# A 2 MB store moves from GpSimd's queue in the middle of a kernel to SyncE's queue behind the last load

## The chip, the cores and the metric

The kernel runs on all 8 cores of one Trainium2 chip (trn2), every core with its own copy of the weights to stream. The metric is the device time in microseconds (us) of the slowest core. A span is the time from a core's first instruction to its last in a profiled execution; the timed runs lie some 32 us above the longest span.

## The reference, cut to what matters

One inference step of a decoder of two layers, for a prompt of 16 + 256 tokens and for 8 sample sequences of 8 tokens each. Layer 0 mixes tokens by an mLSTM with a matrix memory, layer 1 by causal pooling; each is followed by a gated feed-forward with a causal convolution of width 3, and a last RMSNorm gives y. Besides y the step returns new states. The one that matters here is the matrix memory of the sample sequences, 4 heads of 256 x 512 numbers per sequence:

```python
wk = w_k[..., None] * k
C_new = decay_prev[..., None, None] * C + jnp.einsum('bhsk,bhsv->bhkv', wk, v)
```

Per sequence that is 4 x 256 x 512 x 4 bytes = 2 MB. Each core handles one of the 8 sample sequences, and so returns 2 MB of new memory; nothing else in the step reads it.

## The kernel before, in words

Each core holds a window of 56 prompt tokens and the 8 tokens of its sample sequence, and applies all the layers' weights to them. The weights come as a list of `N_CHUNKS` chunks, most of them [128, 2048] floats (1 MB), through a ring of `SLOTS` = 9 slots and some further slots that take over the space of tiles no longer needed. SyncE's queue issues every load of the list in order (L327 to L367); it waits on `chunk_used` until TensorE has used the chunk that was in the slot before. TensorE takes the chunks in the same order (`wide`, L385, for most of them).

The stages in order: keys, queries and gates; weighing the tokens; values; the gates of the output; the output matrix of the mixer (chunks from `OUT0`); the first feed-forward (chunks from `FFN0`: five blocks of 16 up-projection chunks, 8 tail chunks, 43 down-projection chunks); the pooling layer (4 chunks); the second feed-forward; the last norm.

The old sample memory is loaded into the tile `c_st` (traced as c_state) ahead of the output gates. In the first block of the first feed-forward, TensorE makes the update of each of its 8 parts (`new_state`, L681), and VectorE adds it to the decayed memory (`new_states`, L1216) and counts `cn_ready` up to 8. GpSimd's queue stores the results: it waits for `m_ready`, then for `cn_ready`, and issues the store of the memory (L1304); behind it on the same queue stand the stores of `c_prompt` (256 KB) and of two small normalisers (L1307 to L1310), and six loads that wait for the last chunk of the mixer (L1312 to L1317: gain rows, pooling bands, old pooling rows; TensorE asks for them in the fourth block of the first feed-forward). After that GpSimd copies the last gate columns of each unit of the feed-forwards (`ends`), and VectorE reuses a buffer once that is done.

At the end SyncE's queue stands at two waits for the two halves of y, issues a store for each (L370), and then waits for all stores: `y_stored`, `stored` (8 stores of GpSimd's queue) and `conv_stored`. The work between the last chunk and y is short: squares of each half (L822), a sum over the two halves (L402), root and reciprocal (L826, L996), and one scaling of each half (L981, L1293).

Of the kernel before, what the change touches and what calls it, by code (L numbers as in the profile page):

```python
# [35 lines left out]
H, DK, DV = 4, 256, 512  # L36
# [79 lines left out]
def chunk_source(c):  # L116

    if c < FFN0:
        return "mix", c, CHUNK
    up = UP_G * KT  # L120
    for i, first in enumerate((FFN0, FFN1)):
        if first + up <= c < first + up + N_TAIL:
            return "tails", i * N_TAIL + c - first - up, 4 * TAIL
    before = sum(N_TAIL for first in (FFN0, FFN1) if c >= first + up + N_TAIL)
    return "weights", c - FFN0 - before, CHUNK


def used_before(c):

    return c + 1 - sum(k <= c for k in K_AT)  # L130
# [32 lines left out]
def program(nc, I, O):  # L163
    with ExitStack() as ctx:
        def sb(name, shape, dt=F32, scope=ctx):
            return scope.enter_context(nc.sbuf_tensor(name, shape, dt))

        def sem(name):
            return ctx.enter_context(nc.semaphore(name))
# [15 lines left out]
        c_st = sb("c_state", [P, H, 2, DV])  # L185

        def stages(*plans):

            out = []
            for plan in plans:  # L190
                with ExitStack() as scope:
                    out.append([sb(name, shape, dt, scope) for name, shape, dt in plan])
            need = max(sum(int(np.prod(s[1:])) * 4 for _, s, _ in plan) for plan in plans)
            sb(f"held_for_{plans[0][0][0]}", [P, (need + 31) // 32 * 8])
            return out
# [7 lines left out]
             ("gain_rows", [P, D], F32), ("conv_end", [P, FT, 4], F32), ("past_T", [P, 8, 2, NS], F32), ("bands_r", [P, 2 * TW], F32)])  # L203
        states = [("wk_sample", [P, 2, DK], F32), ("cp_out", [P, DV], F32), ("blend", [P, H, TW], F32)]
        (w_hi, w_lo), (*_, early0), (wk_win, cp_out, blend, gsb, E, taps) = stages(
            [("w_high", [P, 2, 1024], F32R), ("w_low", [P, 2, 1024], F32R)],
            [(f"{name}_place", shape, dt) for name, shape, dt in states] + [("early_slot0", [P, CHUNK], F32)],
# [95 lines left out]
        cn_mm, cn_ready, cp_ready, n_ready = sem("c_new_mm"), sem("c_new_ready"), sem("cp_ready"), sem("n_ready")  # L303
# [2 lines left out]
        past_mm, band_ready, g_done = sem("past_mm"), sem("band_ready"), sem("g_done")  # L306
        m_ready = sem("m_ready")
        u_ready, pool_mm, y_ready = sem("u_ready"), sem("pool_mm"), [sem("y_ready_scalar"), sem("y_ready_vector")]
        stored, conv_stored, y_stored = sem("stored"), sem("conv_stored"), sem("y_stored")

        block = ctx.enter_context(nc.Block())

# [6 lines left out]
        @block.sync  # L319
        def _(sp):  # L320
            sp.dma_start(par_a[:, :], I["par_a"]).then_inc(in_a, 16)
            for n in range(4):
                sp.dma_start(xa[:, n], I["x_all"].rearrange("p (q i d) -> p q i d", q=4, i=NKT)[:, n]).then_inc(in_xa[n], 16)
                if n == 1:

                    sp.dma_start(slots[0][:, 0:FOLD], I["mix"][0][:, 0:FOLD]).then_inc(first_landed, 16)  # L326
            for c in range(N_CHUNKS):  # L327
                if c == 1:
                    sp.dma_start(wg.rearrange("p k n -> p (k n)"), I["w_gate"]).then_inc(in_g, 16)
                if c == 4:  # L330
                    sp.dma_start(x[:, :], I["x_win"]).then_inc(in_x, 16)
                if c == 6:
                    sp.dma_start(par_b[:, :], I["par_b"]).then_inc(in_b, 16)
                    sp.dma_start(par_r[:, 0:NCR], I["par_r"]).then_inc(in_b, 16)
                    sp.dma_start(par_s, I["par_s"]).then_inc(in_b, 16)
                if c == O_AT[0]:

                    sp.wait_ge(ra_sqrt, 1)
                    sp.dma_start(c_st[:, :, :, :].rearrange("p h k v -> p (h k v)"), I["state_c"]).then_inc(in_c, 16)
                slot, old, _ = SLOT[c]  # L340

                if old in K_AT:
                    sp.wait_ge(lo_done, 2 * (K_AT.index(old) + 1))
                elif old is not None:
                    sp.wait_ge(chunk_used, used_before(old))
                elif slot >= SLOTS:
                    place = FURTHER[slot - SLOTS]
                    sp.wait_ge(k_used, HALVES)
                    if place == "keys":
                        sp.wait_ge(s_mm, 2)  # L350
                        sp.wait_ge(own_mm, 1)
                        sp.wait_ge(win_keys_mm, 1)
                    if place == "parameters":
                        sp.wait_ge(mix_ready, 1)
                    if place == "tokens":

                        tiles = (slot - SLOTS - FURTHER.index(place) + 1) * CHUNK / (NKT * P)
                        sp.wait_ge(z_mm, 4 * int(np.ceil(tiles / 4)))
                name, at, n = chunk_source(c)
                if c == N_CHUNKS - 1:  # L360

                    sp.dma_start(slots[slot][:, 0:FOLD], I[name][at][:, 0:FOLD]).then_inc(landed[slot], 16)
                    sp.dma_start(slots[slot][:, FOLD:], I[name][at][:, FOLD:]).then_inc(final_landed, 16)
                elif c == 0:
                    sp.dma_start(slots[slot][:, FOLD:], I[name][at][:, FOLD:]).then_inc(landed[slot], 16)
                else:
                    sp.dma_start(slots[slot][:, 0:n], I[name][at]).then_inc(landed[slot], 16)  # L367
            for n in range(2):
                sp.wait_ge(y_ready[n], 1)
                sp.dma_start(O["y"][:, n * CW:(n + 1) * CW], xn[:, n * CW:(n + 1) * CW]).then_inc(y_stored, 16)  # L370
            sp.wait_ge(y_stored, 32)
            sp.wait_ge(stored, 16 * 8)
            sp.wait_ge(conv_stored, 16 * 2)

        @block.tensor
# [919 lines left out]
        @block.gpsimd  # L1295
        def _(pool):
            G = nc.gpsimd
            G.memset(eps[:, :], EPS)
            G.memset(ones_row[:, :], 1.0).then_inc(consts, 1)
            pool.dma_start(O["pool_kept"], I["pool_keep"]).then_inc(stored, 16)  # L1300
            pool.wait_ge(m_ready, 1)
            pool.dma_start(O["m_end"], m_end[:, :]).then_inc(stored, 16)
            pool.wait_ge(cn_ready, 2 * H)
            pool.dma_start(O["c_sample"], c_st[:, :, :, :].rearrange("p h k v -> p (h k v)")).then_inc(stored, 16)  # L1304
            pool.wait_ge(n_ready, 1)
            pool.wait_ge(cp_ready, 1)
            pool.dma_start(O["c_prompt"], cp_out[:, :]).then_inc(stored, 16)  # L1307
            pool.dma_start(O["n_sample"], n_new).then_inc(stored, 16)
            with nc.allow_non_contiguous_dma(reason="128 normalisers"):
                pool.dma_start(O["n_prompt"], np_out).then_inc(stored, 16)  # L1310

            pool.wait_ge(chunk_used, used_before(FFN0 - 1))  # L1312
            for q in range(3):
                pool.dma_start(gain_rows[32 * q:32 * q + 1, :], I["gains"][q:q + 1, :]).then_inc(in_pool, 16)
            pool.dma_start(bands_[:, :], I["bands"]).then_inc(in_pool, 16)
            for j in range(2):
                pool.dma_start(old_[TW * j:TW * j + PADW, :], I["pool_old"][j]).then_inc(in_pool, 16)  # L1317

            def ends(i):

                for u in range(UNITS):
                    nt = 4 if u < UNITS - 1 else TAIL // P
                    pool.wait_ge(e_ready, i * UNITS + u + 1)
                    e = E[:, u % 2, 0:nt]
                    if u == 0 and i:
                        pool.wait_ge(conv_stored, 16)
                    G.tensor_copy(conv_end[:, 4 * u:4 * u + nt, 0:2], e[:, :, WP:WP + 2])
                    G.tensor_copy(conv_end[:, 4 * u:4 * u + nt, 2:4], e[:, :, EW - 2:EW]).then_inc(e_kept, 1)
                pool.wait_ge(e_kept, (i + 1) * UNITS)
                pool.dma_start(O["conv"][i], conv_end[:, :, :].rearrange("p f s -> p (f s)")).then_inc(conv_stored, 16)  # L1330

            ends(0)
            pool.wait_ge(u_ready, 1)
            for j in range(2):
                pool.dma_start(O["pool_u"][j], u_tok[TW * j + TW - 23:TW * j + TW, :]).then_inc(stored, 16)
            ends(1)
# [180 lines left out]
```

## Time and profile before

| | |
|---|---|
| timed runs | 1154.29, 1154.47, 1156.41 us; median 1154.47 |
| profiled execution | span 1122.1 us on the slowest core (1117.7 to 1122.1 over the cores); the timed median lies 32.4 us above it |
| busy share of the span | PE 71%, weight loads of PE 28%, DVE 13%, ACT 11%, GpSimd 1% |
| moved | 351.94 MB, of it 3.31 MB written; mean 314 GB/s |
| GpSimd's queue | 736 packets, 3.01 MB |
| chain that ended last | DMA 70%, PE 28%, the rest 2% |

PE is TensorE, DVE VectorE, ACT ScalarE, POOL GpSimd; SPq and POOLq are the queues of SyncE and GpSimd. The profile shows one execution on its slowest core, core 6. The DMA share is the mean busy share of the core's 16 transfer engines in a stretch; GB/s counts loads and stores together. An engine can be busy with packets that take long and move little, so share and GB/s are read together. PEclk is the granted clock of TensorE as a share of its upper level.

### The profile page before, as it was taken

How to read it: one execution, taken by the hardware profiler on the slowest of the kernel's cores; microseconds unless marked ns; L12 is line 12 of the kernel's file. 1: busy time of each engine (PE TensorE's matmuls, PEld its weight loads, DVE VectorE, ACT ScalarE, POOL GpSimd, SP SyncE). 2: the span in 40 equal slices, each digit the busy share in tenths (PEclk: the TensorE clock that was granted, in tenths of full speed). 3: DMA queues.
4: the chain of work that ended last, by engine and by line, in shares of the span. 5: the costliest groups of instructions: out<-in, count | busy, mean ns of one | idle time of the engine just before them, and what ended most of it. 6: DMA issues, size and time to landing. Idle time of an engine off the chain costs nothing.

```text
span 1122.1 us, 8970 instructions; the slowest of 8 cores (1117.7 to 1122.1 us)
## 1 busy us (share of the span) xinstructions
PE 798.5 (71%) x3782; PEld 315.2 (28%) x3782; DVE 141.1 (13%) x473; ACT 128.7 (11%) x261; POOL 16.0 (1%) x66
## 2 busy tenths in 40 slices
PE   2289999999993666767656666676666666666665
PEld 2287767423320111212212121321111111221211
DVE  0133431001110101102110000300010102100000
ACT  1162301002000110111110000101010101110000
POOL 0000000000010000000000000000000000000000
PEclk6589999999996999999999999899999999999999
DMA  2886999599999999999999999999999999999997
GB/s 70 221 268 222 333 337 332 202 314 340 345 339 171 337 336 345 345 330 347 341 315 345 338 338 343 340 336 343 343 338 338 342 334 342 341 331 336 342 342 245
DMA packets 50128, 351.94 MB, mean 314 GB/s; under 512 B 5776, under 2 KB 5984, under 8 KB 9896
## 3 DMA queue, kind: packets, MB, share of 16 engines
q1 hardware_dynamic: 49352, 348.36, 93.3%
q0 software_dynamic: 736, 3.01, 1.1%
q8 instruction: 30, 0.49, 0.2%
q14 instruction: 10, 0.08, 0.0%
HBM read 348.09 MB, written 3.31 MB: 313 GB/s over the span
## 4 chain that ended last, share of the span: by engine, by line
DMA 70%; PE 28%; DVE 1%; SPq 1%; ACT 0%; issue 0%; DVEq 0%
DMA ring<-in_weights 44%; DMA late_slot<-in_weights 17%; PE bank L385 15%; DMA ring<-in_tails 5%; DMA x_all<-in_x_all 4%; PE bank L568 3%; PE bank L642 2%; PE bank L643 2%; PE bank L644 2%; PE bank L583 2%; PE bank L681 1%; SPq L326 1%; PE bank L509 0%; PE bank L451 0%; PE bank L774 0%
## 5 line engine op out<-in xcount | busy, mean ns | idle before, releaser
L385 PE MATMUL bank<-ring,uT 128*64 128x512 f32 (+1 forms) x1432 | 342.4, 605 | 143.2 <-DMA ring<-in_weights 128.6
L385 PE MATMUL bank<-ring,hT 128*64 128x512 f32 x568 | 140.0, 613 | 79.8 <-DMA ring<-in_weights 79.8
L385 PEld LDWEIGHTS bank<-ring,uT 128*64 128x64 f32 x1432 | 91.7, 138 | 370.1 <-DMA ring<-in_weights 209.3
L385 PEld LDWEIGHTS bank<-ring,hT 128*64 128x64 f32 x568 | 41.5, 138 | 176.5 <-issue 175.9
L385 PE MATMUL bank<-late_slot,uT 128*64 128x512 f32 (+1 forms) x280 | 66.6, 596 | 28.8 <-DMA late_slot<-in_weights 26.1
L1237 DVE COPY gate_ext<-par_b 128x8 f32<-128x8 f32 (+1 forms) x22 | 3.7, 169 | 418.5 <-PE bank L692 374.8
L953 ACT ACTIVATE tapped<-gate_ext,par_b 128x66 f32<-128x66 f32 x86 | 31.0, 431 | 188.6 <-DVE gate_ext L1239 188.6
L946 ACT ACTIVATE gate_tok<-bank,stat 128x512 f32<-128x512 f32 (+1 forms) x22 | 13.8, 674 | 249.3 <-PE bank L385 249.3
L1244 DVE SCALAR_TENSOR_TENSOR tapped<-gate_ext,par_b,tapped 128x66 f32<-128x66 f32 x172 | 37.9, 282 | 33.3 <-ACT tapped L953 32.6
L642 PE MATMUL bank<-u_high,w_high 128*128 128x282 f32 x128 | 39.2, 307 | 0.0
L385 PE MATMUL bank<-late_slot,hT 128*64 128x512 f32 x120 | 29.1, 602 | 14.2 <-DMA late_slot<-in_weights 14.2
L385 PEld LDWEIGHTS bank<-late_slot,uT 128*64 128x64 f32 x280 | 17.6, 136 | 73.8 <-DMA late_slot<-in_weights 43.4
L643 PE MATMUL bank<-u_low,w_high 128*128 128x282 f32 x128 | 38.0, 297 | 0.0
L417 PE MATMUL bank<-ones 128*128 128x128 f32 x46 | 13.1, 429 | 34.9 <-DMA x_all<-in_x_all 33.9
L644 PE MATMUL bank<-u_high,w_low 128*128 128x282 f32 x128 | 37.8, 296 | 0.0
L568 PEld LDWEIGHTS bank<-mix,x_all 94*128 94x128 f32 x192 | 29.3, 191 | 4.9 <-issue 4.9
L568 PE MATMUL bank<-mix,x_all 94*128 94x224 f32 (+1 forms) x192 | 30.5, 317 | 0.0
L642 PEld LDWEIGHTS bank<-u_high,w_high 128*128 128x128 f32 x128 | 24.7, 193 | 1.8 <-issue 1.7
L643 PEld LDWEIGHTS bank<-u_low,w_high 128*128 128x128 f32 x128 | 24.8, 194 | 0.0
L644 PEld LDWEIGHTS bank<-u_high,w_low 128*128 128x128 f32 x128 | 24.8, 193 | 0.0
L822 ACT ACTIVATE xn<-x 128x512 f32<-128x512 f32 x6 | 3.7, 624 | 167.9 <-DVE x L1223 150.4
L991 DVE TENSOR_TENSOR w_low<-ring,w_high 128x1024 fp32r<-128x1024 f32 x16 | 19.5, 1222 | 19.2 <-ACT w_high L804 19.2
(220 smaller groups left out, 421.9 us busy)
## 6 DMA issues: line engine op xcount, KB each, us to landing
ring<-in_weights SPq DMA_DIRECT2D x203, 1024.0 KB, 31.9
ring<-in_mix SPq DMA_DIRECT2D x49, 1024.0 KB, 12.3
late_slot<-in_weights SPq DMA_DIRECT2D x46, 1024.0 KB, 31.8
ring<-in_tails SPq DMA_DIRECT2D x14, 768.0 KB, 28.4
early_slot<-in_mix SPq DMA_DIRECT2D x9, 1024.0 KB, 8.5
late_slot<-in_mix SPq DMA_DIRECT2D x4, 1024.0 KB, 8.7
x_all<-in_x_all SPq DMA_DIRECT2D x4, 564.0 KB
c_state<-in_state_c SPq DMA_DIRECT2D x1, 2048.0 KB, 16.5
```

Source lines behind the costliest of these rows:

```text
L326: sp.dma_start(slots[0][:, 0:FOLD], I["mix"][0][:, 0:FOLD]).then_inc(first_landed, 16)
L385: m = pe.matmul(out[TW * j:TW * j + TW, 0:rhs[j].shape[-1]], lhs[j], rhs[j], start=first, stop=last)
L417: pe.matmul(bank[0][:, 0:P], ones_row[:, :], ones_row[:, :], start=True, stop=True)
L568: m = pe.matmul(out, xa[:, f // 4, i, f % 4 * P:(f % 4 + 1) * P], weights[:, i], start=i == 0, stop=i == NKT - 1)
L583: m = pe.matmul(bank[2][:, :], z[:, H * TW:], w[:, 0:DV], **ends)
L642: pe.matmul(out, wh, uh[:, kt, :], start=kt == 0, stop=False)
L643: pe.matmul(out, wh, ul[:, kt, :], start=False, stop=False)
L644: m = pe.matmul(out, wl, uh[:, kt, :], start=False, stop=kt == KT - 1)
L946: A.activation(gsb[:, u % 2, 0:n], bank[b][:, 0:n], ACT.Copy, scale=r[:, 1 + 2 * i:2 + 2 * i]).then_inc(gsb_ready, 1)
L953: m = A.activation(taps[:, u % 2, f, :], E[:, u % 2, f, 2:EW], ACT.Identity, bias=tap_par[:, i, 3, ft:ft + 1], scale=tap_par[:, i, 2, ft:f ...
L991: V.tensor_tensor(w_lo[:, k % 2], slots[SLOT[c][0]][:, (k % 2) * 1024:(k % 2 + 1) * 1024], w_hi[:, k % 2].bitcast(F32), ALU.subtract).then ...
L1244: m = V.scalar_tensor_tensor(to[:, f, :], e[:, f, j:j + EW - 2], tap_par[:, i, j, ft:ft + 1], to[:, f, :], ALU.mult, ALU.add)
```

## The change

The store of the sample memory is taken out of GpSimd's queue. SyncE's queue issues it, after the wait for `cn_ready`, behind the load of the last chunk and ahead of the waits for y. It has a semaphore of its own, `c_stored`, for which SyncE waits at the end; `stored` now counts 7 stores.

```diff
-        stored, conv_stored, y_stored = sem("stored"), sem("conv_stored"), sem("y_stored")
+        stored, conv_stored, y_stored, c_stored = sem("stored"), sem("conv_stored"), sem("y_stored"), sem("c_stored")
...
                     sp.dma_start(slots[slot][:, 0:n], I[name][at]).then_inc(landed[slot], 16)
+            sp.wait_ge(cn_ready, 2 * H)
+            sp.dma_start(O["c_sample"], c_st[:, :, :, :].rearrange("p h k v -> p (h k v)")).then_inc(c_stored, 16)
             for n in range(2):
                 sp.wait_ge(y_ready[n], 1)
                 sp.dma_start(O["y"][:, n * CW:(n + 1) * CW], xn[:, n * CW:(n + 1) * CW]).then_inc(y_stored, 16)
             sp.wait_ge(y_stored, 32)
-            sp.wait_ge(stored, 16 * 8)
+            sp.wait_ge(stored, 16 * 7)
+            sp.wait_ge(c_stored, 16)
             sp.wait_ge(conv_stored, 16 * 2)
...
             pool.dma_start(O["m_end"], m_end[:, :]).then_inc(stored, 16)
-            pool.wait_ge(cn_ready, 2 * H)
-            pool.dma_start(O["c_sample"], c_st[:, :, :, :].rearrange("p h k v -> p (h k v)")).then_inc(stored, 16)
             pool.wait_ge(n_ready, 1)
             pool.wait_ge(cp_ready, 1)
             pool.dma_start(O["c_prompt"], cp_out[:, :]).then_inc(stored, 16)
```

## Rows read from the trace of the kernel before

**Rows 1.** The page's 40 slices of the span: DMA share in tenths, and GB/s.
```profile
DMA  2886999599999999999999999999999999999997
GB/s 70 221 268 222 333 337 332 202 314 340 345 339 171 337 336 345 345 330 347 341 315 345 338 338 343 340 336 343 343 338 338 342 334 342 341 331 336 342 342 245
```

**Rows 2.** Window of core 6: busy us (count) by engine, PEclk, DMA share, GB/s.
```profile
366.00:1100.00 734.00, 488.56 (x2110) 143.96 (x2110) 68.97 (x298) 63.45 (x148) 8.81 (x46) 0.99 1.00 339
```

**Rows 3.** The chain that ended last, around the store: start, us, what.
```profile
321.98 44.65 DMA ring<-in_weights
366.68 1.96 PE bank L385 x8
368.65 33.33 DMA ring<-in_weights
```

**Rows 4.** DMA issues of core 6: count, KB each, us from issue to landing.
```profile
ring<-in_weights SPq DMA_DIRECT2D x203, 1024.0 KB, 31.9
...
out_c_sample<-c_state POOLq DMA_DIRECT2D x1, 2048.0 KB, 23.8
...
out_y<-xn SPq DMA_DIRECT2D x2, 256.0 KB, 2.4
```

**Rows 5.** Timeline of GpSimd on core 6, around the store: start us, us, instruction.
```profile
326.99 0.57 POOL L1304 DMA_DIRECT2D out_c_sample<-c_state  x1 [207.97 <-DVE c_state L1216]
327.55 0.55 POOL L1307 DMA_DIRECT2D out_c_prompt<-cp_out  x1
```

**Rows 6.** Windows of 4 us of core 6 around the store.
```profile
324.00:328.00 4.00, 4.00 (x17) 1.06 (x14) 0.75 (x1) 0.00 (x0) 1.01 (x2) 1.00 1.03 358
...
340.00:344.00 4.00, 0.00 (x0) 0.00 (x0) 0.00 (x0) 0.00 (x0) 0.00 (x0) 0.84 1.65 122
344.00:348.00 4.00, 0.00 (x0) 0.00 (x0) 0.00 (x0) 0.00 (x0) 0.00 (x0) 0.50 0.60 27
...
356.00:360.00 4.00, 0.27 (x2) 0.27 (x4) 0.00 (x0) 0.00 (x0) 0.00 (x0) 0.50 0.63 84
```

**Rows 7.** DMA queues of core 6 in 328 to 366 us: packets, MB, share.
```profile
core 6 of [0, 1, 2, 3, 4, 5, 6, 7], span 1122.1 us
...
q1 hardware_dynamic: 741, 5.42, 71.2%
q0 software_dynamic: 480, 2.59, 30.1%
```

**Rows 8.** DMA queue of SyncE on core 0 in 328 to 366 us.
```profile
core 0 of [0, 1, 2, 3, 4, 5, 6, 7], span 1122.1 us
...
q1 hardware_dynamic: 883, 6.44, 71.8%
```

**Rows 9.** DMA queue of SyncE on core 3 in 328 to 366 us.
```profile
core 3 of [0, 1, 2, 3, 4, 5, 6, 7], span 1121.3 us
...
q1 hardware_dynamic: 992, 7.24, 74.9%
```

**Rows 10.** Windows of core 6 behind the stores of m_end and the convolution's ends.
```profile
120.00:124.00 4.00, 4.00 (x22) 1.48 (x19) 0.00 (x0) 0.44 (x1) 0.00 (x0) 1.00 0.98 328
...
588.00:592.00 4.00, 3.15 (x8) 1.08 (x10) 0.00 (x0) 0.00 (x0) 0.00 (x0) 0.57 0.89 271
```

**Rows 11.** Window of core 0 over the second stall.
```profile
352.00:364.00 12.00, 7.24 (x20) 2.06 (x20) 1.04 (x7) 1.95 (x5) 0.32 (x2) 0.64 0.86 218
```

**Rows 12.** Timeline of core 6 at the end: last load, last chunk's wait, y stores.
```profile
1084.30 5.39 SPq L363 DMA_DIRECT2D ring<-in_weights  x1
...
1115.11 0.36 PEld L385 LDWEIGHTS bank<-ring,hT 128*64 128x64 f32 x4 [0.50 <-DMA ring<-in_weights]
...
1118.78 0.82 SPq L370 DMA_DIRECT2D out_y<-xn  x2
```

**Rows 13.** Windows of core 6 at the end.
```profile
1112.00:1115.00 3.00, 2.49 (x14) 0.91 (x12) 0.00 (x0) 0.00 (x0) 0.00 (x0) 1.00 0.31 127
1115.00:1119.00 4.00, 2.04 (x12) 0.91 (x8) 2.03 (x4) 2.36 (x6) 0.00 (x0) 1.00 0.00 0
```

## The prediction

> **What bounds the kernel now.** I read the slices first: from the fourteenth of the forty on, every slice but the last has its transfer engines busy nine tenths or more and moves 315 to 347 GB/s; the thirteenth moves 171 GB/s although the engines are as "busy" as ever [rows 1]. Then the windows: from 366 to 1100 us the DMA share is 1.00 at 339 GB/s, while PE is busy 489 of 734 us [rows 2]. A chunk of weights is 1.05 MB, so it takes 3.09 us to come in, and the chain shows PE spending 1.9 us on the eight matmuls of one and then waiting on the next [rows 3]. The load issues say the same: a chunk lands 31.9 us after it is issued [rows 4], so ten are always queued, and no pause of PE of a few us leaves the transfer engines without work. What the end of the span waits for is therefore the number of bytes in SyncE's stream and every us in which that stream doesn't move at 339 GB/s.
>
> The chain has one step longer than its neighbours: 44.65 us from 321.98 on, against 33.33 us for the next [rows 3]. It is the stretch in which GpSimd issues the store of the sample memory, at 326.99 us, with eight small transfers behind it on its queue [rows 5]. The fine windows show what happens on core 6: 358 GB/s before, then 122, 27 and, after a short recovery, 84 GB/s, with PE idle and its granted clock at 0.50 where the row of 324 us had 1.00 [rows 6]. So the store costs the stream more than its bytes: behind it follow two stalls in which hardly anything moves.
>
> **The change, part by part.** *Removed from the middle: 2.10 MB on GpSimd's queue.* The size of the loss is worked out per core. Between 328 and 366 us the stream should carry 38 us x 339 GB/s = 12.9 MB. On core 6 SyncE's queue carried 5.42 MB, the work of 16.0 us, so 22.0 us are lost [rows 7]; on core 0 it is 6.44 MB, 19.0 us lost [rows 8]; on core 3 it is 7.24 MB, 16.6 us lost [rows 9]. GpSimd's queue moved 2.59 MB there [rows 7]: 2.10 MB of the store (6.2 us at 339 GB/s) and 0.49 MB of the small ones (1.4 us), which stay. The rest, 9.0 us on core 3 and 14.4 us on core 6, is the stall. Bytes alone give the lower bound of the gain, 6.2 us; bytes and stall the upper one. I take bytes and stall together, since no other store leaves anything like it: the windows behind the store of m_end (a few bytes) and of the convolution's ends (86 KB) move 328 and, in the worst four us, 271 GB/s [rows 10]. The 2.10 MB are what sets this place apart, though the trace can't prove it: c_prompt (256 KB) and the two normalisers follow close behind.
>
> *What that leaves at the end.* As DMA has no slack from 366 us on, time given back there is time off the end. Core 3: 1121.3 - 16.6 + 1.4 = 1106.1 us. Core 0: 1122.1 - 19.0 + 1.4 = 1104.5. Core 6: 1122.1 - 22.0 + 1.4 = 1101.5. The other five by the same sum lie no higher than core 3, so the slowest is at 1106.1, which is 16.0 us under the 1122.1 of now. Where the second stall stays (the row of 84 GB/s on core 6 [rows 6]), core 0 sets the end: its 352 to 364 us moved 218 GB/s [rows 11], 12 x (1 - 218/339) = 4.3 us, so 1108.8. Where paired cores share out what one has too much, the mean over the cores, about 1103.6, is the lower end.
>
> *Moved past on GpSimd's queue.* c_prompt and the two normalisers no longer wait for the new memory, but only for cp_out and n_new, which are ready at the end of the mixer; the six loads behind them (gains, bands, old pool rows) then wait only for the last output chunk, which is used before the new memory is made. Their 0.49 MB cost their 1.4 us there as here. The first reader of the loads is in the fourth block of the first feed-forward, long after, and the next work of GpSimd is a copy that waits for DVE in any case. No cost, no gain.
>
> *Added on SyncE's queue: one wait and one issue.* The wait on the new memory was met at 327 us [rows 5], so it holds nothing up. The last load is issued at 1084.30 and its issue is over at 1089.69 us [rows 12]; GpSimd's issue of the store took 0.57 us [rows 5], and even at the 5.39 us of that last load SyncE is free at 1095, far ahead of the y stores at 1118.78 [rows 12]. Behind the new instruction stand only these and the final waits.
>
> *The store's own transfer.* It queues behind 30 us of loads, so its bytes move when the engines run out of loads. Before y, core 6 has this room: in 1112 to 1115 us 3 x (339 - 127) = 636 KB, and in the next 4 us, without any transfer, 1356 KB [rows 13]; together 1.99 MB of the 2.10 MB. The chain of squares, root and scaling between the last chunk (1115.11) and the y issue (1118.78) is the cover [rows 12]. What sticks out is 0.11 MB / 339 GB/s = 0.3 us. The other bound is that the y stores find an engine that got its last load latest and must first do its sixteenth of the store, 6.2 us behind 1115.1 against 1118.8: 2.5 us, and 0.4 us more if mixing loads and stores slows the last loads. I take 0.7 us, near the lower end, as most engines are idle by 1113 (share 0.31 [rows 13]). If the cover were gone, the store would cost 6.2 us.
>
> The Trainium skill (DMA: Bandwidth & Descriptors, "Issuing engines are not separate DMA queues") says that transfers issued from different engines run on the same 16 DMA engines and interleave, and that spreading them saves only issue time. By that rule taken alone the sum would be 0 and the time 1154.5; the traced 4 us without a transfer is what would make the place in time count.
>
> **Sum.** -16.0 (bytes and stalls in the middle) + 0.7 (end) = -15.3 us. The profiled span is 1122.1 us; the timed runs have a median of 1154.47, so about 32.4 us lie around the span, and the change doesn't touch them. Predicted: 1154.47 - 15.3 = 1139.2 us. The likeliest case's own range: spans from 1103.6 + 0.3 to 1108.8 + 2.9, so 1136 to 1144 us.
>
> **Rivals.** A (58%): the sum above.
>
> B (18%): the stall comes along. If it is the chip's answer to eight cores writing 2.1 MB each, it stands after the store at the end too, and the y stores fall into it. Price: 340 to 348 us moved a mean of 75 GB/s [rows 6], so 8 x (1 - 75/339) = 6.2 us, and 8 us with a part of the second one: 1122.1 - 16.0 + 0.7 + 8 = 1114.8, or 1147 us. For it: the first stall begins about 13 us after the store starts. Against: nothing shows that such a stall holds writes that end the program; the y stores land in 2.4 us [rows 4], but they are a quarter of the size.
>
> C (12%): the stall belongs to the transfers that stay on GpSimd's queue. Then it moves with them to an earlier place and only the bytes are gained: -6.2 + 0.7 = -5.5, 1149.0 us. For it: c_prompt and the normalisers lie just ahead of the stall. Against: the windows behind other stores [rows 10].
>
> D (5%): no change. The bytes only change places: 6.2 us less in the middle, 6.2 us more at the end, 1154.5 us. It needs the stall to stay and the 4 idle us not to be usable, as when the store doesn't start until SyncE's last load has landed in full and y waits for all of it. Beside it stands the rule of the Trainium skill named above, which would give the same time.
>
> E (7%): slower. Eight cores that write at once, with no loads between, drain at the stalled rate all along: the mean of 122, 27 and 84 GB/s [rows 6] is 78 GB/s, and 2.10 MB take 26.9 us with the y stores behind them. The room before y is worth 5.9 us, so 26.9 - 5.9 - 16.0 = +5.0, 1159.5 us. It decides below 2.10 MB / (16.0 + 5.9) = 96 GB/s. For it: on core 6 the store needed 23.8 us from issue to landing [rows 4]. Against: that was beside loads.
>
> **Numbers.** Faster by over 0.2% (2.3 us, about what a measurement of this kernel can tell from none): A, B and C, 88%. Within 0.2%: D, 5%. Slower: E, 7%. The range reaches from A's lower end, 1136, over B and C to 1150 and leaves out D and E.
>
> **What would show it.** Right: the eleventh to the fourteenth slice all over 330 GB/s and no PE wait over 4 us about 340; granted clock 1.00 there; GpSimd's queue at 0.9 MB; the store issued by SyncE about 1075 us and landing some 30 us later; the y stores about 3.7 us behind the last chunk, landing in 2.4 to 4 us; span near 1107. B: the y stores land in 8 us or more. C: windows under 150 GB/s soon after c_prompt's new place. E: a gap of over 20 us between the last matmul and the end. I am wrong above all if the stall isn't the store's.

## The result and the profile after

The change took the median from 1154.29 to 1146.2 us over 9 runs each, -8.1 us; the ratio is 0.993 (95% interval 0.9908 to 0.9953). That lies inside the range of 1136 to 1150 us, at half of the 15.3 us that were forecast and above the likeliest case's own 1136 to 1144. On a second chip the ratio was 1.0012 (0.9965 to 1.006), which says how little the time of the slowest core can resolve here: in most executions some pairs of cores are granted the clock 0.81 of the upper level in part of the mixer and end some 20 us later than the rest (1127.2 us on core 0 of one execution, granted 0.81 from 160 to 280 us after PE had been busy from 80 us on, and 1108.1 on its core 2, granted 1.00), and one such pair sets the time. So the numbers below are, beside the times, *spans of undisturbed cores*: the median over all cores of those pairs whose two mean granted clocks are 0.95 or more, always as the difference to the kernel before on the same chip, because chips differ by up to 11 us.

The slices of the page after show that the hole is smaller and sits elsewhere: the eleventh slice moves 216 GB/s, and from the twelfth on all is full. The lower slices from the sixth to the ninth stand in and just behind a stretch in which this core was granted 0.76 to 0.87 (120 to 240 us; 1.00 in the profile of before).

```profile
DMA  2885978579999999999999999999999999999997
GB/s 70 228 267 182 334 249 273 183 248 320 216 337 336 342 334 339 343 330 335 339 340 316 340 342 335 337 336 340 335 340 338 337 338 338 337 320 336 339 339 277
```

The timeline of GpSimd on core 6 and its windows of 4 us say what stands there now. c_prompt goes at 286.39 us and n_prompt at 287.51; 333 GB/s become 104, 64 and, after a recovery, 68, much as in [rows 6], with no 2 MB store within 800 us.

```profile
286.39 0.58 POOL L1308 DMA_DIRECT2D out_c_prompt<-cp_out  x1 [162.27 <-ACT cp_out L935]
...
287.51 0.54 POOL L1311 DMA_DIRECT2D out_n_prompt<-small  x1
```

```profile
288.00:292.00 4.00, 2.86 (x12) 1.37 (x14) 2.71 (x4) 2.00 (x3) 0.05 (x1) 0.77 0.97 333
292.00:296.00 4.00, 4.00 (x18) 1.31 (x16) 0.00 (x0) 0.00 (x0) 0.00 (x0) 0.80 1.61 104
296.00:300.00 4.00, 4.00 (x22) 1.27 (x20) 0.00 (x0) 0.00 (x0) 0.00 (x0) 1.00 0.44 64
...
304.00:308.00 4.00, 4.00 (x22) 1.38 (x20) 0.00 (x0) 0.00 (x0) 0.00 (x0) 1.00 0.64 68
308.00:312.00 4.00, 4.00 (x22) 1.29 (x20) 0.00 (x0) 0.00 (x0) 0.00 (x0) 1.00 0.99 334
```

The end, in the timeline and the windows, is what was forecast. SyncE issues the store at 1117.31, behind the last load; the y stores follow the last chunk by 3.69 us (3.67 in [rows 12]), and from that chunk to the end of the span it is 1147.9 - 1141.11 = 6.8 us (1122.1 - 1115.11 = 7.0 before).

```profile
1117.31 2.10 SPq L369 DMA_DIRECT2D out_c_sample<-c_state  x1
...
1141.11 0.38 PEld L388 LDWEIGHTS bank<-ring,hT 128*64 128x64 f32 x4 [0.48 <-DMA ring<-in_weights]
...
1144.80 0.82 SPq L372 DMA_DIRECT2D out_y<-xn  x2
```

```profile
1134.00:1138.00 4.00, 3.43 (x16) 0.92 (x12) 0.00 (x0) 0.00 (x0) 0.00 (x0) 1.00 1.00 420
1138.00:1142.00 4.00, 3.49 (x18) 1.23 (x16) 0.00 (x0) 0.46 (x1) 0.00 (x0) 1.00 0.39 165
1142.00:1145.00 3.00, 1.06 (x6) 0.59 (x4) 2.03 (x4) 1.91 (x6) 0.00 (x0) 1.00 0.11 49
```

The load and store issues of core 6 give the landings: the store 28.7 us after its issue, y in 2.2 us (2.4 in [rows 4]). The last line is the odd one: 512 bytes that need 18.6 us.

```profile
out_c_sample<-c_state SPq DMA_DIRECT2D x1, 2048.0 KB, 28.7
out_y<-xn SPq DMA_DIRECT2D x2, 256.0 KB, 2.2
...
out_n_prompt<-small POOLq DMA_DIRECT2D x1, 0.5 KB, 18.6
```

So three theories stood: the stall is n_prompt's (or n_sample's), stored as 128 elements of 4 (or 32) bytes; or it is c_prompt's 256 KB; or, as predicted, the 2 MB store's.

### The profile page after: what moved, and what is told of

It reads as the page before. It is cut to its first block, busy times and chain, and to the rows that moved or that the text cites. A ratio compares the mean times of both kernels' runs of the same rounds, so it can differ in the third digit from the quotient of the medians.

```text
span 1147.9 us, 8971 instructions; the slowest of 8 cores (1136.6 to 1147.9 us)
## 1 busy us (share of the span) xinstructions
PE 828.5 (72%) x3782; PEld 331.9 (29%) x3782; DVE 141.1 (12%) x473; ACT 129.1 (11%) x261; POOL 15.5 (1%) x65
## 4 chain that ended last, share of the span: by engine, by line
DMA 68%; PE 29%; another core or an unknown queue 1%; SPq 1%; DVE 0%; ACT 0%; issue 0%; DVEq 0%
DMA ring<-in_weights 44%; DMA late_slot<-in_weights 16%; PE bank L388 15%; DMA ring<-in_tails 5%; PE bank L571 3%; DMA x_all<-in_x_all 3%; PE bank L645 2%; PE bank L646 2%; PE bank L647 2%; PE bank L586 1%; SPq L326 1%; PE bank L512 0%; PE bank L454 0%; PE bank L420 0%; PE bank L684 0%
## 5 line engine op out<-in xcount | busy, mean ns | idle before, releaser
L388 PE MATMUL bank<-ring,uT 128*64 128x512 f32 (+1 forms) x1432 | 352.7, 621 | 133.5 <-DMA ring<-in_weights 120.4
L645 PE MATMUL bank<-u_high,w_high 128*128 128x282 f32 x128 | 42.3, 330 | 0.0
L646 PE MATMUL bank<-u_low,w_high 128*128 128x282 f32 x128 | 41.0, 320 | 0.0
L647 PE MATMUL bank<-u_high,w_low 128*128 128x282 f32 x128 | 40.8, 319 | 0.0
L388 PE MATMUL bank<-late_slot,hT 128*64 128x512 f32 x120 | 29.0, 601 | 15.2 <-DMA late_slot<-in_weights 15.2
L571 PEld LDWEIGHTS bank<-mix,x_all 94*128 94x128 f32 x192 | 34.9, 224 | 7.4 <-issue 6.6
L571 PE MATMUL bank<-mix,x_all 94*128 94x224 f32 (+1 forms) x192 | 37.0, 361 | 0.0
L645 PEld LDWEIGHTS bank<-u_high,w_high 128*128 128x128 f32 x128 | 28.4, 222 | 2.2 <-issue 2.1
L646 PEld LDWEIGHTS bank<-u_low,w_high 128*128 128x128 f32 x128 | 28.5, 223 | 0.1
L647 PEld LDWEIGHTS bank<-u_high,w_low 128*128 128x128 f32 x128 | 28.5, 222 | 0.0
```

The costliest lines, as they stand in the source:

```text
L388: m = pe.matmul(out[TW * j:TW * j + TW, 0:rhs[j].shape[-1]], lhs[j], rhs[j], start=first, stop=last)
L571: m = pe.matmul(out, xa[:, f // 4, i, f % 4 * P:(f % 4 + 1) * P], weights[:, i], start=i == 0, stop=i == NKT - 1)
L645: pe.matmul(out, wh, uh[:, kt, :], start=kt == 0, stop=False)
L646: pe.matmul(out, wh, ul[:, kt, :], start=False, stop=False)
L647: m = pe.matmul(out, wl, uh[:, kt, :], start=False, stop=kt == KT - 1)
```

## The experiments

Spans of undisturbed cores, with the number of cores behind each median in brackets:

| chip | kernel | span | to before | median time of all runs |
|---|---|---|---|---|
| A | before | 1123.7 (56) | | 1147.24 |
| A | changed | 1116.4 (38) | -7.3 | 1142.57 |
| A | 2 MB store in the middle, normalisers as rows | 1116.3 (26) | -7.4 | 1142.28 |
| A | 2 MB store at the end, normalisers as rows | 1108.4 (28) | -15.3 | 1131.14 |
| A | changed, three small stores repeated | 1127.5 (8) | +3.8 | 1158.42 |
| B | before | 1112.8 (32) | | 1140.73 |
| B | as rows, store in the middle on SyncE's queue | 1107.1 (28) | -5.7 | 1133.53 |
| B | as rows, store at the end on GpSimd's queue | 1099.4 (16) | -13.4 | 1126.97 |
| B | as rows, 2 MB store left out | 1098.6 (16) | -14.2 | 1127.99 |
| B | changed, normalisers stored early | 1097.9 (10) | -14.9 | 1124.5 |
| C | before | 1113.1 (46) | | 1139.65 |
| C | changed | 1105.0 (20) | -8.1 | 1135.37 |
| C | 2 MB store at the end, normalisers as rows | 1099.1 (26) | -14.0 | 1124.45 |
| C | changed, normalisers stored early | 1098.9 (30) | -14.2 | 1124.53 |

**Which of the small stores stalls the stream.** The three are issued again, 50 to 63 us apart, in the second feed-forward of the changed kernel.

```diff
                 for u in range(UNITS):
                     pool.wait_ge(e_ready, i * UNITS + u + 1)
+                    if i and u in (2, 4, 6):
+                        pool.wait_ge(stored, 16 * (7 + (u - 2) // 2))
+                        with nc.allow_non_contiguous_dma(reason="128 normalisers"):
+                            to, src = {2: ("n_prompt", np_out), 4: ("n_sample", n_new), 6: ("c_prompt", cp_out[:, :])}[u]
+                            pool.dma_start(O[to], src).then_inc(stored, 16)
```

> The changed kernel, and in its second feed-forward three stores are issued a second time from GpSimd's queue, with the same data to the same outputs: n_prompt (128 elements of 4 bytes) ahead of the copy of the third unit, n_sample (128 elements of 32 bytes) ahead of that of the fifth, c_prompt (256 KB) ahead of that of the seventh. These places lie some 50 us apart in a stretch that otherwise moves 339 GB/s. Theory of the small elements: the 8 us or so behind n_prompt move under 150 GB/s (perhaps those behind n_sample too), and behind c_prompt over 280 GB/s; the time is 6 to 14 us above the changed kernel's. Theory of c_prompt: only the third place falls under 150 GB/s. Theory of the prediction, that the stall is the 2 MB store's: none of the three places falls under 280 GB/s.

The timeline of GpSimd on core 4 and the windows behind each issue:

```profile
843.71 0.56 POOL L1329 DMA_DIRECT2D out_n_prompt<-small  x1 [37.43 <-DVE gate_ext L1242]
907.10 0.55 POOL L1329 DMA_DIRECT2D out_n_sample<-small  x1 [36.94 <-DVE gate_ext L1242]
957.55 0.54 POOL L1329 DMA_DIRECT2D out_c_prompt<-cp_out  x1 [38.13 <-DVE gate_ext L1242]
```

```profile
848.00:852.00 4.00, 0.55 (x4) 0.00 (x0) 0.00 (x0) 0.00 (x0) 0.00 (x0) 0.96 0.53 14
852.00:856.00 4.00, 0.00 (x0) 0.00 (x0) 0.00 (x0) 0.00 (x0) 0.00 (x0) 0.50 0.42 78
...
860.00:864.00 4.00, 1.05 (x4) 0.00 (x0) 0.00 (x0) 0.00 (x0) 0.00 (x0) 0.50 0.70 78
...
908.00:912.00 4.00, 3.31 (x16) 0.69 (x12) 2.25 (x10) 0.70 (x2) 0.00 (x0) 1.00 0.98 339
...
960.00:964.00 4.00, 2.21 (x10) 0.60 (x12) 1.05 (x5) 0.42 (x1) 0.00 (x0) 1.00 1.01 345
```

Only n_prompt does it, and PE, busy 0.55 us of the 4 ahead, is granted its lower clock level, 0.50, again. Behind n_sample and c_prompt the stream moves 339 and 345 GB/s on core 4, and no window of 4 us behind them falls under 291 on any core. The three stores cost 1127.5 - 1116.4 = 11 us of span, of which the 256 KB of c_prompt are worth 0.8 us at 339 GB/s; nearly all the rest is that of 512 bytes. The theory of c_prompt falls here. A stall needs no 2 MB store either; that the 2 MB store leaves none of its own is for the next runs to show.

The two dips of core 4, and of [rows 6], have an explanation of their own. Core 5 has the same two, from 846 to 856 and from 858 to 866 us, though its own n_prompt had landed after 11.9 us, at 852.7:

```profile
840.75 0.56 POOL L1329 DMA_DIRECT2D out_n_prompt<-small  x1 [37.65 <-DVE gate_ext L1242]
...
860.00:864.00 4.00, 2.20 (x8) 0.64 (x4) 0.56 (x3) 1.17 (x4) 0.31 (x2) 0.77 0.40 18
```

That of core 4 needed 20.7 us, until 864.4. Cores 6 and 7, whose stores landed at 851.5 and 851.8, and cores 0 to 3 have one dip each. So, if the cores' times start together, a core's store stalls its neighbour in the pair too, and a pair whose stores go far enough apart stalls twice. The profiles of before and of the changed kernel bear it out: pairs that issue n_prompt 2.3 to 3.4 us apart have two dips, pairs that issue it 0.7 to 1.2 us apart have one.

**The stall without the move, and both.** The 9 columns of the normalisers are transposed once by TensorE and stored as 9 rows of 512 bytes; once with the 2 MB store at its new place, once at its old one.

```diff
-OUTPUTS = dict(... n_sample=[P, 2 * H], ... n_prompt=[P, 1],
+OUTPUTS = dict(... n_sample=[2 * H, P], ... n_prompt=[1, P],
...
+            pe.wait_ge(old_ready, 2)
+            pe.transpose(bank[5][0:2 * H + 1, 0:P], small[:, 32:33 + 2 * H], ident).then_inc(nrow_mm, 1)
...
+            act.wait_ge(nrow_mm, 1)
+            A.activation(nrow[0:2 * H + 1, :], bank[5][0:2 * H + 1, 0:P], ACT.Copy).then_inc(nrow_ready, 1)
...
-            pool.dma_start(O["n_sample"], n_new).then_inc(stored, 16)
-            with nc.allow_non_contiguous_dma(reason="128 normalisers"):
-                pool.dma_start(O["n_prompt"], np_out).then_inc(stored, 16)
+            pool.wait_ge(nrow_ready, 1)
+            pool.dma_start(O["n_sample"], nrow[0:2 * H, :]).then_inc(stored, 16)
+            pool.dma_start(O["n_prompt"], nrow[2 * H:2 * H + 1, :]).then_inc(stored, 16)
```

> The changed kernel, with the two normalisers stored as 9 rows of 512 bytes instead of 128 elements of 32 and of 4 bytes: TensorE transposes the 9 columns once, ScalarE copies them, and the host turns the rows back. Theory of the small elements: no stall is left at the end of the mixer (every 8 us there over 280 GB/s) and the time falls another 6 to 11 us below the changed kernel's 1146, to 1135 to 1140. Theory of c_prompt, which stays as it is: the stall stays, the time is within 0.2% of the changed kernel's.

> The kernel before, its 2 MB store in the middle on GpSimd's queue, with the normalisers stored as 9 rows of 512 bytes. Theory of the small elements: no stall behind the 2 MB store, the windows of 8 us behind it all over 280 GB/s, and the time 9 to 14 us below the kernel before; what it lacks against the same edit with the store at the end is the price of the bytes alone, 5 to 6 us. Theory of c_prompt: the stall stays and the time is within 0.2% of the kernel before. Theory of the prediction: as that of c_prompt, since the 2 MB store is still there.

> The changed kernel once more, on the chip of the other runs, for its ratio to the kernel before: 0.993 as measured, 5 to 11 us. Every theory expects the same; it is the number that the other two are held against.

With the store at the end, on core 2, n_prompt is issued at 260.96 us and lands in 8.1 us; the windows behind it are full but for one of 311 GB/s.

```profile
260.96 0.52 POOL L1318 DMA_DIRECT2D out_n_prompt<-mix  x1
```

```profile
264.00:268.00 4.00, 4.00 (x20) 1.36 (x22) 0.42 (x1) 0.00 (x0) 0.00 (x0) 1.00 0.97 346
268.00:272.00 4.00, 4.00 (x20) 1.29 (x18) 0.00 (x0) 0.00 (x0) 0.00 (x0) 1.00 0.98 311
272.00:280.00 8.00, 8.00 (x40) 2.73 (x38) 0.00 (x0) 0.00 (x0) 0.00 (x0) 1.00 1.00 338
```

With the store in the middle, on core 0, two windows of 8 us fall a little: 8 x (1 - 289/339) + 8 x (1 - 278/339) = 2.6 us.

```profile
336.00:344.00 8.00, 2.32 (x6) 0.85 (x8) 0.00 (x0) 0.00 (x0) 0.00 (x0) 0.63 0.98 289
344.00:352.00 8.00, 4.92 (x21) 1.27 (x18) 0.00 (x0) 0.00 (x0) 0.00 (x0) 0.94 0.93 278
```

The four spans of chip A make a square: moving the store gives 7.3 us with the stall and 1116.3 - 1108.4 = 7.9 us without it; taking the stall away gives 7.4 us with the store in the middle and 8.0 us with it at the end. The two prices add up to 15.3 us. With the 2 MB store at its old place the stall is gone, so it was not the store's. The expectation for the store in the middle without the stall, 9 to 14 us below before, was too high by 1.6 us at least. Chip C was to give the same sum:

> The changed kernel, on the chip of the two that follow and of the kernel before: a median span of the undisturbed cores 7 us under that of the kernel before, whatever the chip.

> The changed kernel with the normalisers as rows of 512 bytes, again: if the two prices add, 15 us under the kernel before in the span of the undisturbed cores and 8 us under the changed kernel, a ratio to the kernel before of about 0.986.

It is -8.1 and -14.0 us in span, so the move is worth 8.1 us there and the stall 5.9. The median time of the kernel with both is 1124.45 against 1139.65 before, and on chip A 1131.14 against 1147.24: 15.2 and 16.1 us. It beats both kernels of this case.

**Queue or place.** Normalisers as rows; the store in the middle, but on SyncE's queue; and at the end, but on GpSimd's. In both the store behind the last load is taken out.

```diff
+                if c == FFN0 + 26:
+                    sp.wait_ge(cn_ready, 2 * H)
+                    sp.dma_start(O["c_sample"], c_st[:, :, :, :].rearrange("p h k v -> p (h k v)")).then_inc(c_stored, 16)
```

```diff
             ends(1)
+            pool.wait_ge(cn_ready, 2 * H)
+            pool.wait_ge(chunk_used, used_before(N_CHUNKS - 3))
+            pool.dma_start(O["c_sample"], c_st[:, :, :, :].rearrange("p h k v -> p (h k v)")).then_inc(c_stored, 16)
```

> Normalisers as rows of 512 bytes, and the 2 MB store on SyncE's queue but in the middle, ahead of the load of the 27th chunk of the first feed-forward. It tells queue from place. If the place in time counts: as with the store in the middle on GpSimd's queue, a median span of the undisturbed cores of 1116 us (1114 to 1118), some 8 us above the 1108.4 of the store at the end. If the queue counts (packets of a second queue cost the load stream more than their bytes): 1109 to 1112.

> Normalisers as rows of 512 bytes, and the 2 MB store at the end but from GpSimd's queue, issued when the third chunk from the end has been used, some 9 us ahead of the y stores. If the place counts: a median span of the undisturbed cores of 1108 to 1111, up to 2 us above the store on SyncE's queue, as it shares the engines with the last loads. If the queue counts: 1113 or more.

The chip was another than the expectations were written for, so the differences count: -5.7 and -13.4 us; the ratios to before are 0.9949 (0.9909 to 0.9989) and 0.9859 (0.98 to 0.9918). From middle to end is worth 7.7 us here, though the queue changes from SyncE's to GpSimd's; on chip A it was 7.9 us with the queue changing the other way. If the chips agree in this, the place is worth 7.8 us and the queue 0.1. The Trainium skill (DMA: Bandwidth & Descriptors, "Issuing engines are not separate DMA queues") states that transfers started by ScalarE, SyncE or GpSimd run on the same 16 DMA engines and interleave, whichever engine started them; these two differences agree.

**What the store still costs at the end.** It is left out, and c_sample isn't written.

```diff
-            sp.wait_ge(cn_ready, 2 * H)
-            sp.dma_start(O["c_sample"], c_st[:, :, :, :].rearrange("p h k v -> p (h k v)")).then_inc(c_stored, 16)
...
-            sp.wait_ge(c_stored, 16)
```

> Normalisers as rows of 512 bytes, and the 2 MB store of the sample memory left out altogether (c_sample isn't written). It gives the price of the store at the end. If it is hidden behind the last norm, as the prediction has it but for 0.3 to 2.9 us: a median span of the undisturbed cores of 1105.5 to 1108.1, against the 1108.4 with the store. If it isn't hidden: 1102, 6 us less.

The span is 14.2 us under that of before on chip B, where the kernel with the store at the end has -15.3 and -14.0 on the other two chips, and -13.4 from GpSimd's queue on the same chip. That is no price that these spans, which leave about 1 us open, can show.

**The same stall where the stream has slack.** In the changed kernel, n_sample and n_prompt go ahead of c_prompt, still as elements of 32 and 4 bytes.

```diff
             pool.wait_ge(n_ready, 1)
-            pool.wait_ge(cp_ready, 1)
-            pool.dma_start(O["c_prompt"], cp_out[:, :]).then_inc(stored, 16)
             pool.dma_start(O["n_sample"], n_new).then_inc(stored, 16)
             with nc.allow_non_contiguous_dma(reason="128 normalisers"):
                 pool.dma_start(O["n_prompt"], np_out).then_inc(stored, 16)
+            pool.wait_ge(cp_ready, 1)
+            pool.dma_start(O["c_prompt"], cp_out[:, :]).then_inc(stored, 16)
```

> The changed kernel, with n_sample and n_prompt (still 128 elements of 32 and of 4 bytes) stored ahead of c_prompt, so that they go once the normalisers are there, some 100 us sooner, at about 160 us; SyncE's stream waits for free slots between 200 and 230 us (202 GB/s in that slice of the page before). If a stall costs only where the stream has no slack: the stall of some 20 us is to be seen behind 160 us, and the median span of the undisturbed cores is 1108 to 1111, 5 to 8 us under the changed kernel's 1116.4. If a stall costs wherever it stands: 1115 to 1118.

> The changed kernel with the two normalisers' stores ahead of c_prompt's, again: if a stall where the stream has slack costs nothing, the same as with rows of 512 bytes within 2 us; if it costs a part, between that and the changed kernel.

On core 2, which is undisturbed, n_prompt goes at 161.98 us and the stall follows it, down to 14 GB/s:

```profile
161.98 0.55 POOL L1309 DMA_DIRECT2D out_n_prompt<-small  x1
...
168.00:172.00 4.00, 4.00 (x26) 3.68 (x24) 0.00 (x0) 0.71 (x2) 0.00 (x0) 1.00 0.33 14
...
160.00:180.00 20.00, 20.00 (x114) 14.10 (x114) 3.79 (x24) 2.12 (x6) 1.12 (x2) 1.00 0.93 201
...
200.00:220.00 20.00, 20.00 (x81) 6.82 (x79) 0.71 (x2) 1.40 (x3) 0.00 (x0) 1.00 0.84 290
```

The same two stretches on an undisturbed core of chip B without the stall (core 4, rows, the store at the end on GpSimd's queue):

```profile
160.00:180.00 20.00, 20.00 (x116) 14.21 (x115) 3.73 (x24) 2.12 (x6) 0.00 (x0) 1.00 1.00 344
...
200.00:220.00 20.00, 20.00 (x83) 7.34 (x83) 0.71 (x2) 1.39 (x3) 0.00 (x0) 1.00 0.48 164
```

Without the stall the stream has slack between 200 and 220 us: PE is busy all the time and the transfer engines half of it. The stall takes 20 us x (344 - 201) GB/s = 2.9 MB from 160 to 180 us, and 20 us x (290 - 164) GB/s = 2.5 MB of it come back in the slack.

The spans are 14.9 and 14.2 us under before, as much as with rows; the ratio to before on chip B is 0.9837 (0.9779 to 0.9895). Two lines moved do what the transposition does. The stall was shorter than the 20 us expected, about 8 us.

**What about n_prompt stalls.** Again three further stores in the second feed-forward: 128 elements of 4 bytes to places 2 KB apart, then 16 elements of 4 bytes side by side, then c_prompt.

```diff
...
+                            to, src = {2: (O["c_prompt"][:, 0:1], np_out), 4: (O["n_prompt"][0:16], np_out[0:16, :]), 6: (O["c_prompt"], cp_out[:, :])}[u]
+                            pool.dma_start(to, src).then_inc(stored, 16)
```

> The changed kernel with three further stores in the second feed-forward: ahead of the third unit 128 elements of 4 bytes to places 2 KB apart (the first column of c_prompt), ahead of the fifth the first 16 elements of n_prompt, 4 bytes each and side by side, ahead of the seventh c_prompt once more (256 KB, which also mends its first column). If the stall comes with elements of 4 bytes wherever they go: the 12 us behind the first fall under 150 GB/s as behind n_prompt, and those behind the second by an eighth of it. If it comes from many small elements in the same few hundred bytes: nothing under 280 GB/s behind the first, a shorter dip behind the second. Behind the third neither expects any.

Core 4: issues at 810.81 and 860.58 us, and the lowest windows behind them.

```profile
810.81 0.56 POOL L1329 DMA_DIRECT2D out_c_prompt<-small  x1 [36.64 <-DVE gate_ext L1242]
860.58 0.51 POOL L1329 DMA_DIRECT2D out_n_prompt<-small  x1 [36.65 <-DVE gate_ext L1242]
```

```profile
816.00:820.00 4.00, 2.27 (x10) 0.48 (x8) 0.00 (x0) 0.00 (x0) 0.00 (x0) 1.00 0.95 301
...
864.00:868.00 4.00, 2.86 (x16) 0.69 (x12) 0.48 (x2) 0.05 (x1) 0.00 (x0) 1.00 1.11 301
868.00:872.00 4.00, 1.79 (x10) 0.48 (x8) 0.00 (x0) 0.00 (x0) 0.00 (x0) 0.99 0.87 285
```

As many elements of the same size, spread out, leave 301 GB/s in the worst 4 us on this core and 291 on any, against 14 behind n_prompt. The sixteen side by side go with 4 x (1 - 301/339) + 4 x (1 - 285/339) = 1.1 us on this core, and with windows of 162 and 178 GB/s on cores 6 and 7; their size is uncertain, as core 4 also has a window of 233 GB/s at 892 us, with none of its three stores near. So it isn't the element of 4 bytes by itself, but many of them in the same few hundred bytes. The Trainium skill (DMA: Bandwidth & Descriptors, "Specifications") states that transfers of under 512 B are done by read-modify-write. No run here shows that step itself; the spread elements and those of n_sample are under 512 B too and leave no such stall, so here their size alone doesn't decide. Why many in one place do it stays open.

## Why the prediction was right in its range and wrong in a step

The gain had the right sign, and the time lies in the range because that was stretched to 1150 us over the rivals B and C; the sum itself, 1139.2 us, was 7.0 us too low. That the number held is owed to the width, not to the mechanism.

- *What bounds the kernel:* right. The stream has no slack from the mixer's end on; 7 to 8 us given back in it came off the end each time, and ahead of its slack (200 to 220 us) the same stall cost nothing that the spans show.
- *Size of the loss, "I take bytes and stall together":* this step failed. The sum of 16.0 us was about right (15.3 on chip A for both, 14.0 on chip C), but it belongs to two causes, and the change took away only one, the 7.3 to 8.1 us of the store. The stall, another 5.9 to 8.0 us, was n_prompt's, stayed on GpSimd's queue and moved with it: rival C, given 12%, whose sign, windows under 150 GB/s soon behind c_prompt's new place, is what came. The text held against it that other stores leave the stream quiet [rows 10]; none of those has many tiny elements side by side. Two views of before would have told more. On core 7 the store, issued at 323.64, had landed 15.1 us later, at 338.7, and both dips come after that; and the 512 bytes of n_prompt, issued at 325.27, needed 24.9 us, until 350.2:

```profile
323.64 0.57 POOL L1304 DMA_DIRECT2D out_c_sample<-c_state  x1 [206.54 <-DVE c_state L1216]
```

```profile
out_c_sample<-c_state POOLq DMA_DIRECT2D x1, 2048.0 KB, 15.1
...
out_n_prompt<-small POOLq DMA_DIRECT2D x1, 0.5 KB, 24.9
```

```profile
344.00:348.00 4.00, 0.58 (x2) 0.00 (x0) 0.00 (x0) 0.00 (x0) 0.00 (x0) 0.50 0.61 37
...
356.00:360.00 4.00, 1.19 (x6) 0.14 (x2) 2.25 (x10) 1.92 (x3) 0.00 (x0) 1.00 0.87 29
```

  The second dip, at 29 GB/s, comes when no small store of core 7 is under way any more. The n_prompt of core 6 still was, until 328.63 + 31.3 = 359.9 us, and core 6 has its second dip at the same time [rows 6]:

```profile
328.63 0.54 POOL L1310 DMA_DIRECT2D out_n_prompt<-small  x1
...
out_n_prompt<-small POOLq DMA_DIRECT2D x1, 0.5 KB, 31.3
```

- *Rival C's size:* -5.5 us, measured -7.3 and -8.1 in span and -8.1 in time. Its term of the bytes, 6.2 us, was too small: beside loads the stream also moves less while the store is under way, 2.6 us in the two windows above, which makes 8.8 us on that core; the four spans put the whole at 7.3 to 7.9 us.
- *The moved small transfers, "no cost, no gain":* wrong for n_prompt, which brought the stall to 288 us; right for the six loads (they go at 319.94 us and after, and 320 to 360 us move 337 GB/s). Nine small transfers stand behind the store, not eight; nothing hangs on it.
- *SyncE's new wait and issue:* right. The issue is over at 1119.41, 25 us before the y stores.
- *The store's own transfer, +0.7 us:* it is hidden, -0.2 us by the profile and nothing that the run without it can show. The room was reckoned at 339 GB/s, but the window in which the last loads and the store run together moves 420.
- *"About 32.4 us lie around the span":* wrong. In every later execution that lists its cores, of this kernel or of the changed one, the time is 1.7 to 1.9 us above the longest span. The profiled execution of before was one without a disturbed pair, at 1122.1 us; a time of 1154.47 us less 1.8 leaves a longest span of 1152.7, so the timed runs, whose cores aren't listed, must have had one. Span and median are not of one kind; only the difference could be carried over. The chip of that profile isn't on record, so its spans (median 1120.2 us) can't be set against the undisturbed cores of the nine runs after it (1118.5 us, 16 cores) either.
- *Rivals B, D and E:* B and E are out, as y lands in 2.2 us behind the store. D is what the second chip's ratio looks like, but the undisturbed spans of chips A and C (-7.3, -8.1) exclude it.

## What to carry to other kernels

A hole beside a large transfer isn't its own until something separates them: look for the transfer whose landing time is out of all proportion to its size, and repeat the suspects one by one in a quiet stretch of the same kernel. Where the stream of loads is the bound, a store belongs where the transfer engines run dry, and a store that can't be made harmless belongs where the stream waits anyway. Compare like with like on the same chip, and don't set the span of one profiled execution against the median of others.

## What the runs showed of the hardware that was not expected

128 elements of 4 bytes, side by side in 512 bytes, hold up the transfers of the core that stores them and of its neighbour in the pair (cores 4 and 5, 6 and 7): 14 GB/s in the worst 4 us instead of 339, for some 10 us behind each store. One core's store is enough, if the cores' times start together, as the second dips above show. The same data as one row of 512 bytes lands in 8.1 us beside loads and leaves no dip under 311 GB/s on that core; 128 such elements 2 KB apart leave 291 at least.

A core whose last loads and a store run together moved 420 GB/s, where loads alone move 339. That isn't because other cores had finished: with normalisers as rows and the store at the end (chip A) core 2 moves 403 in such a window and core 4 moves 414, while no core ends before 1106.7 us; without the store the tail of core 4 on chip B stays at 347 or less.

```profile
1092.00:1096.00 4.00, 1.97 (x9) 0.57 (x8) 0.00 (x0) 0.00 (x0) 0.00 (x0) 1.00 1.02 403
```
